# Side pass: retention steps interleaved with the paged attention, and the next pass's input rows loaded before the final norm

### Which function is being tuned?

```python
def sample_layer(x, ckv_pool, kr_pool, s_ret, page_table, W):
    h = half_ffn(x, ...)                      # h + 0.5 * SwiGLU(RMSNorm(h))
    u = rms_norm(h, W["mix_norm"])
    q_lat, q_rope, c_kv, k_r, rq, rk, rv, rg, ga, gb = mixer_inputs(u, pos, W)
    past_ckv = ckv_pool[page_table].reshape(B, past_len, KV_RANK)
    past_kr = kr_pool[page_table].reshape(B, past_len, MLA_ROPE)
    ...
    o_lat = latent_attend(q_lat, q_rope, keys_ckv, keys_kr, pos, ...)
    o_ret, s_new = ret_chunk(rq, rk, rv, s_ret, ret_log_gamma())   # 4 heads, state 128 x 256 each
    h = mixer_output(h, o_lat, o_ret, rg, ga, gb, W)
    h = half_ffn(h, ...)
```

### What was edited?

`mla_samples` and `retention_side` become generators. After every fifth block of the attention (128 blocks, 128 // 24 = 5) the main loop runs one step of retention: 4 steps for the heads, 16 for the pairs, one for the group norm. The sum over the samples of a head, which was collected in two PSUM banks, is now added up by VectorE in `cens[0]`, since the attention holds banks 4 to 7. The loads of a pass's input rows are split off into `load_x_dma`, which is called for the next pass after the second FFN, ahead of `final_norm_out`; the transposes stay in `load_x`.

```diff
-        def load_x(pas):
+        def load_x_dma(pas):
             if pas.kind == "side":
                 self.dma(xin[0][0:NMETA, :], meta, [], [hid_b], "xin")
                 self.dma(xin[0][NMETA:NSIDE, :], xs, [], [hid_b], "xin")
+            else:
+                for tt in range(4):
+                    r0 = (pas.c * 4 + tt) * P
+                    self.dma(xin[tt][:, :], x[r0:r0 + P, :], [], [hid_b], "xin")
+
+        def load_x(pas):
+            if pas.kind == "side":
...
             else:
-                for tt in range(4):
-                    r0 = (pas.c * 4 + tt) * P
-                    self.dma(xin[tt][:, :], x[r0:r0 + P, :], [], [hid_b], "xin")
                 for k in range(KD):
...
         def retention_side(pas):
-            ob = [self.rbank(5), self.rbank(6)]
...
                 self.copy("act", S_bf[:, h, :], S[:, h, :], [S_b], [Sbf_b])
+                yield
             for h in range(RH):
                 for s in range(NSMP):
...
-                    oh = ob[h // 2][0][0:r, (h % 2) * RDV:(h % 2 + 1) * RDV]
-                    self.mm(oh, qTm[:, h, s, :], Snb[:, :], s == 0, s == NSMP - 1, [qTm_b, sret_b], [ob[h // 2][1]])
-            for h in range(RH):
-                self.copy("act", cens[0][0:r, h, :], ob[h // 2][0][0:r, (h % 2) * RDV:(h % 2 + 1) * RDV], [ob[h // 2][1]], [cens_b[0]])
+                    po_, pob_ = self.bank()
+                    self.mm(po_[0:r, 0:RDV], qTm[:, h, s, :], Snb[:, :], True, True, [qTm_b, sret_b], [pob_])
+                    if s == 0:
+                        self.copy("dve", cens[0][0:r, h, :], po_[0:r, 0:RDV], [pob_], [cens_b[0]])
+                    else:
+                        self.tt("dve", cens[0][0:r, h, :], po_[0:r, 0:RDV], cens[0][0:r, h, :], ALU.add, [pob_, cens_b[0]], [cens_b[0]])
+                    yield
             groupnorm_gate(t, 0)
+            yield
...
         def mla_samples(pas):
...
                     for pg in range(4):
                         self.mm(acc[0:8, 0:256], pT_sb[st_][:, pg * 8:(pg + 1) * 8], nc_[:, pg, :], b == 0 and pg == 0, False,
                                 [sb_["pT_sb"], natb_b[i2]], [accb])
+                    yield
...
-            for pas in passes:
+            load_x_dma(passes[0])
+            for pi_, pas in enumerate(passes):
                 load_x(pas)
...
                 if pas.kind == "side":
-                    mla_samples(pas)
-                    retention_side(pas)
+                    gs_ = mla_samples(pas)
+                    gr_ = retention_side(pas)
+                    nb_tot = NSMP * (npages // 4)
+                    every = max(1, nb_tot // 24)
+                    ib = 0
+                    done_r = False
+                    for _ in gs_:
+                        ib += 1
+                        if not done_r and ib % every == 0:
+                            try:
+                                next(gr_)
+                            except StopIteration:
+                                done_r = True
+                    for _ in gr_:
+                        pass
...
                 ffn(pas.n, 2, W["g2"], W["u2"], W["d2"])
+                if pi_ + 1 < len(passes):
+                    load_x_dma(passes[pi_ + 1])
                 final_norm_out(pas)
```

More of the change, by code:

```diff
@@ L1182, in build @@
                 if pas.kind == "side":
-                    mla_samples(pas)
-                    chk("side:mla")
-                    retention_side(pas)
-                    chk("side:ret")
+                    gs_ = mla_samples(pas)
[13 more added lines that the diff above has]
+                        pass
                 else:
```

### What does the profiler show before the change?

The page is one execution under the profiler, slowest core; times in us unless marked ns, Lnnn a source line. Parts: engine busy times, 40 slices in busy tenths (PEclk is TensorE's granted clock), DMA queues, the critical chain, the costliest instruction groups (busy, mean ns, idle before and its releaser), DMA issues.

```text
span 4445.0 us, 44283 instructions; the slowest of 8 cores (4417.3 to 4445.0 us)
## 1 busy us (share of the span) xinstructions
PE 2663.4 (60%) x14025; PEld 1254.7 (28%) x14025; DVE 1071.0 (24%) x2512; ACT 1008.5 (23%) x1878; POOL 650.7 (15%) x772
## 2 busy tenths in 40 slices
PE   0156666665132945477666468585647858475676
PEld 0122323222011422233322233332223323233333
DVE  0021111111101144332224332223332212332232
ACT  0012222221100113411111531111253111136411
POOL 0223222222021200011110011110001101000010
PEclk9965555555555966688787578797768879676798
DMA  3963333334198933188665048684405869440285
GB/s 47 146 89 48 48 48 47 48 46 61 37 140 123 139 46 53 22 102 123 106 91 77 1 63 101 119 114 63 60 1 67 103 113 118 61 59 1 36 103 98
DMA packets 446064, 329.67 MB, mean 74 GB/s; under 512 B 62660, under 2 KB 396760, under 8 KB 445840
## 3 DMA queue, kind: packets, MB, share of 16 engines
q0 software_dynamic: 400128, 299.81, 50.9%
q1 hardware_dynamic: 45712, 27.04, 2.2%
HBM read 613.15 MB, written 13.41 MB: 141 GB/s over the span
## 4 chain that ended last, share of the span: by engine, by line
PE 52%; DVE 16%; DMA 11%; ACT 11%; issue 9%; DVEq 1%; ACTq 0%; SPq 0%; POOL 0%; POOLq 0%
PE ps L274 46%; ACT U L241 7%; PE ps L277 7%; DVE U L249 3%; DMA wb<-ffn_up 3%; DVE U L245 3%; DVE U L264 2%; DVE uT L249 2%; DVE hT L249 2%; DMA wb<-ffn_down 1%; DMA pidx_sb<-ptab 1%; DMA U<-x 1%; ACT kTh L263 1%; DVE rstd L267 1%; ACT L241 1%
## 5 line engine op out<-in xcount | busy, mean ns | idle before, releaser
L274 PE MATMUL ps<-uT,wb 128*128 128x512 bf16 (+1 forms) x3520 | 650.8, 344 | 218.3 <-DVE uT L249 104.0
L277 PE MATMUL ps<-ident_b,U 128*128 128x128 bf16 (+4 forms) x2744 | 315.9, 277 | 482.2 <-DVE U L249 219.1
L241 ACT ACTIVATE U<-ps 128x512 bf16<-128x512 f32 (+7 forms) x708 | 361.4, 534 | 840.1 <-PE ps L274 804.8
L274 PE MATMUL ps<-wb,uT 128*128 128x512 bf16 (+4 forms) x1632 | 403.7, 411 | 121.0 <-DVE stat L271 56.3
L274 PEld LDWEIGHTS ps<-uT,wb 128*128 128x128 bf16 x3520 | 301.3, 100 | 570.4 <-issue 249.1
L274 PE MATMUL ps<-U 128*8 128x256 bf16 (+5 forms) x1012 | 319.6, 439 | 219.6 <-DVE U L264 106.1
L263 ACT ACTIVATE U<-ps 32x512 bf16<-32x512 bf16 (+10 forms) x333 | 190.3, 572 | 1096.7 <-PE ps L277 721.0
L274 PE MATMUL ps<-U,wb 128*128 128x512 bf16 (+1 forms) x2080 | 381.5, 342 | 79.5 <-DMA wb<-ffn_down 56.4
L277 PEld LDWEIGHTS ps<-ident_b,U 128*128 128x128 bf16 (+4 forms) x2744 | 232.2, 132 | 643.4 <-issue 642.5
L264 DVE COPY U<-ps 128x1024 bf16<-128x1024 bf16 (+6 forms) x341 | 147.7, 433 | 796.8 <-PE ps L277 736.4
L324 POOL DMA_DIRECT2D wb<-w_in x120 | 90.5, 758 | 1591.4 <-PE ps L274 1587.5
(11 more groups left out here) (113 smaller groups left out, 2107.7 us busy)
## 6 DMA issues: line engine op xcount, KB each, us to landing
wb<-ffn_gate POOLq DMA_DIRECT2D x110, 512.0 KB, 8.7
wb<-ffn_up POOLq DMA_DIRECT2D x110, 512.0 KB, 9.9
wb<-ffn_down POOLq DMA_DIRECT2D x110, 512.0 KB, 7.9
wb<-w_in POOLq DMA_DIRECT2D x100, 512.0 KB, 6.3
wb<-w_ret_o POOLq DMA_DIRECT2D x20, 512.0 KB, 7.4
wb<-w_out POOLq DMA_DIRECT2D x20, 512.0 KB, 7.9
U<-x SPq DMA_DIRECT2D x16, 512.0 KB
y<-U SPq DMA_DIRECT2D x16, 512.0 KB, 2.8
```

What stands on the lines that cost most here:

```text
L241: return self.S.add(eng, lambda e: e.activation(out=out, in_=in_, func=func, **kw), reads, writes)
L274: return self.pe(lambda e: e.matmul(out, lhsT, rhs, start=start, stop=stop), reads, writes)
L277: return self.pe(lambda e: e.transpose(out, in_, ident), reads, writes)
```

### How fast was the old version?

| What | us |
|---|---|
| median of 3 runs (lowest, highest) | 4454.15 (4437.37, 4676.4) |
| the profiled execution's own time | 4446.9 |
| its span (slowest core; all cores 4417.3 to 4445.0) | 4445.0 |
| TensorE busy in matmuls | 2663.4 (60%) |
| chain that ended last: PE, DVE, DMA, ACT, issue | 52%, 16%, 11%, 11%, 9% |
| mean granted TensorE clock, by core | 0.716 to 0.723 |
| one block of the side pass's paged attention, start to start in the chain (1080.55 to 1086.88) | 6.33 |
| in the side pass: last full attention block, retention starts, retention ends | about 1087, 1109, 1229 |

### What did the forecast say?

Chains of single waits, not throughput, were taken as the bound. Retention's 64 us plus 52 at four boundaries made 116 off some 4450, a little given back for the clock: 4340 us, 8 times in 10 between 4300 and 4395.

### What happened to the run time?

New time over old: 0.9718, so faster.

| What | before | after |
|---|---|---|
| median of 10 runs, us (lowest) | 4445.94 (4437.37) | 4319.64 (4308.29) |
| profiled execution: span of the slowest core, us | 4445.0 | 4312.9 |
| spans of all cores, us | 4417.3 to 4445.0 | 4294.3 to 4312.9 |
| mean granted TensorE clock, by core | 0.716 to 0.723 | 0.723 to 0.730 |

The ratio is 0.9718, 95% interval 0.9692 to 0.9745: faster by 2.8%, some 125 us.

What follows compares the result with a forecast made beforehand.

Steps and rivals of the forecast that it cites:

- Retention was bound by the round trip through one buffer: Side pass: retention alone took 119 us; a pair took 5.83 us, mostly storing the old state and loading the next.
- What stays of retention: Side pass, retention interleaved with attention: about 55 of 119 us remain on the path, 64 us saved.
- A pair's step: Side pass: a step's second matmul holds up the next block; estimated 2.0 us, or 32 us for 16 pairs.
- The four head steps: Side pass, retention's steps for the heads: they keep about 8.5 us.
- the group norm with its change of table: End of side-pass retention: group norm blocks TensorE 12 us as before; changing the activation table back costs some 2 us.
- the 119 us: Side pass of the kernel before: the time retention alone takes, from 1109.2 to 1228.55, all in the chain.
- The input rows between main passes: Pass ends: 14.7 us from request to transposes; requested after the second FFN, loads have over 20 us to land.
- The boundary behind the side pass: One of four boundaries, 59 us together; loads meet the weight ring's refill, above all here, so 52 counted.
- The clock: Granted clock falls from 0.72 to 0.67 without idle stretches: about 170 us more, about 4500 us; slower by over 2%: 0.03.

### Why was the prediction right?

The main cause of the gain is that single waits for a DMA left the chain that sets the end: in the side pass a state's store and the next state's load through one set of buffers (113.7 us of retention behind the attention became 39.3 us more attention, 830.9 to 870.2), and at the pass boundaries the wait for the input rows (17 us at each of three).

- **Retention was bound by the round trip through one buffer.** This was right, and it is shown: with retention left behind the attention, but with four sets of buffers and loads recorded ahead, the stretch fell from 113.7 to 53.2 us, 60 of the 73 us that the change saved there. With the sets alone, and the load still behind the store on the queue, it was 95.6. The prediction's picture of one chain, not of idle engines filled, is the one that held.
- **What stays of retention.** This is the term that was mis-sized: the prediction left 55 us of 119 and saved 64; 41 of 114 were left (39.3 more in the attention, 1.6 behind it), and 73 saved. Each part cost less than forecast. A pair's step held TensorE for 1.87 us (2.0 predicted), but the two blocks behind it were shorter, 6.2 and 6.3 us instead of 6.35, so that it cost the path 1.6 us: 26 us for 16 pairs, not 32. The four head steps cost some 6 us, not 8.5, and the group norm with its change of table 11, not 14. These make 43 us, where 39.3 were measured. Most of the difference are single blocks that ran in about 5.3 us at a mean granted clock of 0.8 instead of 0.5: on the median core 8 of them after (3 to 10 over the cores) and 5.5 before (0 to 10), some 3 us more saved. Why the blocks behind a step are shorter, and whether the steps bring the single fast ones, is open. And the 119 us, up to 1228.55, took in 5 us that no interleaving removes: in the kernel before, core 2, TensorE works on the mixer's output from 1223.20 on.

```profile
1223.20 7.97 PE L274 MATMUL ps<-wb,uT 128*20 128x512 bf16 x24
```

- **The input rows between main passes.** The prediction counted the wait from the request of the rows, behind the last store of y, to their transposes: 14.7 us at each boundary. Measured were 16.9 to 17.2 us less from pass to pass: the transposes of the rows now start before the last of y has been stored, not behind it.
- **The boundary behind the side pass.** The prediction saw that the loads would meet the weight ring's refill, and gave back 7 us of 59 at four boundaries; this one gained 4.1 us of the 14.7. Its final norm has 20 rows, and the loads go out only 13.0 us earlier than before (0.2 us behind the FFN's last matmul instead of 13.2), where the prediction had over 20 us for every boundary (27 between main passes). The four loads share one dependency record, so one is in flight at a time, and took 25.6 us beside the refill (14.8 before). With a record each all four had landed 15.5 us after the first was requested, and the boundary took 23.0 us instead of 34.6. With the early loads alone it was 34.6 as well, so the interleaving has no part in it. The Trainium skill, page "DMA: Bandwidth & Descriptors", section "Issuing engines are not separate DMA queues", says that DMAs started by SyncE and GpSimd run on the same 16 DMA engines and interleave; the trace agrees, with 23.0 us for a ring load in this stretch against a median of 9.0.
- **The clock.** The fear that the granted clock would fall once the idle stretches were gone did not come true: 0.716 to 0.723 before, 0.723 to 0.730 after. The few us given back for it were not needed. The parts saved some 128 us where the forecast had 116: 9 more in retention and 7 more between the main passes, less some 4 behind the side pass. The total came out 20 us under the forecast 4340, inside its range.
- **The two parts are additive.** The interleaving alone gave a ratio of 0.984, some 71 us; the early loads alone took 36 to 70 us off the spans of one die's cores. No interaction is needed to explain the whole 0.972.

### What carries over to other kernels?

Where the chain shows a store and a load in turn on one buffer, price the change by what is left without them: the compute from the first dependent instruction to the last that a program-ordered engine must wait for, here 1.87 us of the 5.83 us that a pair of head and sample took. More buffers alone are not enough where a load stands behind a waiting store on the same queue; record the loads ahead (or put distance between the steps), which here brought 60 of the 73 us without any interleaving. The Trainium skill's page "DMA: Bandwidth & Descriptors", in "Rules for kernel authors", has the general rule: issue a DMA early, compute, wait late; the 53.2 us with the loads recorded ahead agree, against 95.6 without. A prefetch also needs loads that can be in flight together: four that share a dependency record, next to a weight refill, lost most of what the early start had brought.

### What did the runs show of the hardware?

- A 128 KB state store let the next load go after about 1.8 us in the retention of the kernel before (DMA share 0.14), and beside the page gathers (DMA share 0.35) after 1.8 to 4.7 us with a step every fifth block and 1.8 to 5.7 us, about 4 in the median, with a step after every block.
- A 512 KB load of input rows took 3.1 to 3.5 us between main passes, one at a time with no load of the ring beside it (the first of four 3.9 to 4.5), and up to 8.69 us beside the ring's refill; four in flight together had landed 15.5 us after the first request beside the same refill.
- The granted clock in the paged attention was 0.5 of full speed, the lower level of 1.2 GHz, with TensorE busy for 0.6 of those slices, before and after; single blocks (0 to 10 of 128 on a core) had 0.8 in the mean and took about 5.3 us instead of 6.35.
